# Cache copies from HBM to HBM: descriptors of 4 KB in place of 32 KB

**Profiler page.** The page is one execution under the profiler, slowest core; times in us unless marked ns, Lnnn a source line. Parts: engine busy times, 40 slices in busy tenths (PEclk is TensorE's granted clock), DMA queues, the critical chain, the costliest instruction groups (busy, mean ns, idle before and its releaser), DMA issues.

```text
span 376.2 us, 4858 instructions; the slowest of 8 cores (366.6 to 376.2 us)
## 1 busy us (share of the span) xinstructions
PE 324.8 (86%) x1839; PEld 243.7 (65%) x1839; DVE 275.6 (73%) x214; ACT 199.1 (53%) x231; POOL 160.4 (43%) x94
## 2 busy tenths in 40 slices
PE   0989879889599959999979987998898888988996
PEld 0878758768588859999957664554454444554553
DVE  0667796999969334373535545599889999999995
ACT  2223724577075166274175384475668567666760
POOL 1004459999630001001201003498548566656751
PEclk9999989999699969999989965799999999999999
DMA  6997974986499999999999999669999799999911
GB/s 154 310 343 251 276 257 156 256 301 241 180 233 178 184 254 237 158 192 198 155 246 170 246 292 318 237 236 309 345 287 336 236 302 346 310 330 330 371 61 30
DMA packets 16033, 92.67 MB, mean 246 GB/s; under 512 B 2054, under 2 KB 4295, under 8 KB 6186
## 3 DMA queue, kind: packets, MB, share of 16 engines
q1 hardware_dynamic: 14396, 89.47, 82.7%
q10 hardware_dynamic: 1102, 1.76, 2.0%
q0 software_dynamic: 512, 1.13, 1.3%
HBM read 91.22 MB, written 8.06 MB: 264 GB/s over the span
## 4 chain that ended last, share of the span: by engine, by line
PE 35%; DVE 28%; DMA 22%; issue 7%; ACT 3%; SPq 2%; ACTq 1%; DVEq 0%
DVE w_low L947 21%; DMA w_raw<-weights 10%; DMA w_raw_products<-weights 9%; PE ps L587 9%; PE ps L580 7%; PE ps L581 7%; DMA xn<-xt 4%; PE ps L533 3%; PE ps L553 2%; DVE c_all L1138 2%; PE ps L548 2%; PE ps L549 2%; DVE xn L966 1%; PE ps L679 1%; ACT w_high L743 1%
## 5 line engine op out<-in xcount | busy, mean ns | idle before, releaser
L947 DVE TENSOR_TENSOR w_low<-w_raw,w_high 128x1536 fp32r<-128x1536 f32 (+1 forms) x50 | 140.6, 2819 | 12.5 <-PE ps L553 5.3
L743 ACT ACTIVATE w_high<-w_raw 128x2048 fp32r<-128x2048 f32 x50 | 95.7, 1913 | 40.1 <-DMA w_raw<-weights 22.8
L1193 POOL TENSOR_TENSOR prod<-u,par 128x1024 f32<-128x1024 f32 (+1 forms) x16 | 47.8, 3021 | 40.7 <-DVE u L972 29.1
L548 PE MATMUL ps<-x_high,w_high 128*128 128x258 f32 x192 | 51.5, 302 | 4.1 <-ACT gate L765 4.1
L1223 POOL TENSOR_TENSOR w_low<-w_raw,w_high 128x512 fp32r<-128x512 f32 x28 | 43.8, 1577 | 18.3 <-PE ps L587 14.2
L549 PE MATMUL ps<-x_low,w_high 128*128 128x258 f32 x192 | 50.0, 295 | 0.0
L548 PEld LDWEIGHTS ps<-x_high,w_high 128*128 128x128 f32 x192 | 38.6, 201 | 4.9 <-ACT gate L765 4.3
L549 PEld LDWEIGHTS ps<-x_low,w_high 128*128 128x128 f32 x192 | 38.7, 201 | 0.3
L533 PE MATMUL ps<-xn,w_raw 128*128 128x158 f32 x224 | 33.6, 308 | 2.3 <-ACT glu_sig L779 1.2
L553 PE MATMUL ps<-x_high,w_low 128*128 128x258 f32 x192 | 29.2, 298 | 6.0 <-DVE w_low L947 6.0
L533 PEld LDWEIGHTS ps<-xn,w_raw 128*128 128x128 f32 x224 | 31.8, 195 | 3.7 <-issue 2.9
(11 more groups left out here) (175 smaller groups left out, 561.9 us busy)
## 6 DMA issues: line engine op xcount, KB each, us to landing
w_raw<-weights SPq DMA_DIRECT2D x57, 1024.0 KB, 8.0
w_raw_products<-weights SPq DMA_DIRECT2D x10, 1024.0 KB, 7.3
w_raw_x_low<-weights SPq DMA_DIRECT2D x8, 1024.0 KB, 7.5
xn<-xt SPq DMA_DIRECT2D x4, 516.0 KB, 9.7
k_copy<-cache_k SPq DMA_DIRECT2D x4, 512.0 KB, 30.9
v_copy<-cache_v SPq DMA_DIRECT2D x4, 512.0 KB, 33.6
k_copy<-cache_k SPq DMA_DIRECT2D x2, 511.0 KB, 16.0
v_copy<-cache_v SPq DMA_DIRECT2D x2, 511.0 KB, 25.3
```

Source lines behind the costliest of these rows:

```text
L548: pe.matmul(out, w_high[:, k, tile, :], x_high[:, x_set, k, :], start=k == 0, stop=False)
L743: act.activation(high[s % HIGH][:, :], raw[b][:, :], ACT.Copy).then_inc(high_done, 1)
L947: dve.tensor_tensor(low[s % LOW][:, 0:n], raw[RAW_BUFFER[c][0]][:, 0:n], high[s % HIGH][:, 0:n].bitcast(F32), ALU.subtract).then_inc(low_d ...
L1193: pool.tensor_tensor(prods[n % 2][:, :, t0:t0 + taps], windows(u[:, n, u0:u0 + OWN], taps), by_tap, ALU.mult).then_inc(prod_done, 1)
```

**Starting point.**

- time, median of 3: 378.84 us
- span of the profiled execution, slowest core: 376.2 us
- spans of the 8 cores: 366.6 to 376.2 us
- mean granted TensorE clock, die 0 / die 1: 0.963 / 0.963
- TensorE, VectorE, ScalarE, GpSimd busy: 86%, 73%, 53%, 43%
- bytes moved by DMA, mean rate: 92.67 MB, 246 GB/s
- DMA queue of SyncE: packets, MB: 14396, 89.47

**Computes.**

```python
def dilated_attention_sample(q, k_new, v_new, k_buf, v_buf, dilation, window):
    T = q.shape[1]
    Lb = k_buf.shape[1]
    kc = jnp.concatenate([k_buf, k_new], axis=1)
    vc = jnp.concatenate([v_buf, v_new], axis=1)
    ...
    keep = min(window, Lb + T)
    return o, lse.transpose(0, 2, 1), kc[:, -keep:], vc[:, -keep:]

def mixer_outputs(x, attn_outs, attn_lses, u_ext, gates, ...):
    alpha = jax.nn.softmax(jnp.stack(attn_lses, axis=0), axis=0)
    o = jnp.einsum('gbth,gbthe->bthe', alpha, jnp.stack(attn_outs, axis=0)).astype(x.dtype)
    a = o.reshape(B, T, ATTN_WIDTH) @ w_attn_out
    c = causal_dwconv(u_ext, conv_w, conv_b)
    c = jax.nn.silu(layernorm(c, conv_ln_g, conv_ln_b)) @ w_conv_out
    g_a, g_c = jnp.split(gates, 2, axis=-1)
    merged = jax.nn.sigmoid(g_a) * a + jax.nn.sigmoid(g_c) * c
    h = x + merged @ w_o
    hn = rmsnorm(h, norm2_g)
    return h + jnp.square(jax.nn.relu(hn @ w_ff1)) @ w_ff2
```

**Change tried.** Each of the 15 copies is issued with a bound of 4096 bytes on one descriptor, so it is cut into pieces of at most 4 KB. Bytes, source, destination, order and place in the queue are the same, and the weight loads are not touched.

```diff
 COPY_AT = KV_AT[0] + 7
+COPY_ROW = 4096
...
                 if COPY_AT <= c < COPY_AT + len(copies):
                     dst, src = copies[c - COPY_AT]
-                    sp.dma_start(dst, src).then_inc(copied, 16)
+                    sp.dma_start(dst, src, max_dma_last_dim=COPY_ROW).then_inc(copied, 16)
```

**Estimate beforehand.** The weight stream was taken to bound the kernel from about 100 to 220 us; a few us of queue won, 1 to 3 us of it reaching TensorE, gave 377 us, 8 times in 10 between 367 and 384 us.

**Effect.** Slower: a run takes 2.5% more time than it did.

| | before | with 4 KB descriptors |
|---|---|---|
| time, median | 379.73 us (377.53 to 381.2, 5 runs) | 390.96 us (386.89 to 394.96, 5 runs) |
| ratio | 1 | 1.0251, 95% interval 1.0174 to 1.0327 |
| span, slowest core of the profiled execution | 376.2 us (core 3) | 389.2 us (core 5) |
| span, mean of the 8 cores | 371.3 us | 381.0 us |

Two of the five runs with 4 KB descriptors were disturbed (one die longer than the other) and are left out of the ratio, which is why it is smaller than that of the two medians.

A forecast was written before the change was run, and what follows sets the result against it.

The forecast's parts named there:

- Where the kernel is bound: From about 100 to 220 us, where the copies travel, the weight stream bounds the kernel, with DMA engines always busy.
- The copies cost about 63 us of the queue: From 100 to 220 us the weights alone would take 57 us at 325 GB/s; the copies cost the other 63 us.
- The pieces win a few us of queue: Where copies travel, short pieces win a few us of queue, at most 22; most copy cost is HBM traffic, which stays.
- It spreads the copies that had fewer than sixteen pieces: The change was said to spread copies that had fewer than sixteen pieces over all engines; no size given.
- TensorE gets back 1 to 3 us: Of the queue time won, TensorE regains 1 to 3 us; its idle time in these stretches is 11.6 us.
- The way to the other side: Each short piece pays a fixed HBM write cost: 12 us of queue, about 6 reaching the chain, 385 us; slower: 0.22.

**Why the prediction was wrong.**

**Where the kernel is bound: right.** It was said that from about 100 to 220 us the weight stream sets the pace and that the copies travel in it. With 4 KB descriptors the weight load issued at 107.2 us took 31.4 us to land in place of 24.0. Over these 120 us the eight cores moved 195 GB/s in the mean in place of 211, which is 9.8 us more for the same bytes, and they ended 9.7 us later.

**"The copies cost about 63 us of the queue": about right.** In the trace of the kernel before, the copies' own packets took 34.3 us of the queue. The rest was in the weights: a weight packet took 593 ns while copies were under way and 397 ns otherwise, which over the 1854 packets among the copies is 22.7 us (196 ns times 1854 over 16 engines). Together that is 57 us.

**"The pieces win a few us of queue": the step that failed.** The sign was wrong. The same bytes in short pieces took 43.5 us of the queue in place of 34.3. The argument was that most of the copies' cost is HBM traffic, which stays. It left out that the same traffic can cost more or less by how it is cut and which pieces each engine gets, and the change alters both.

**"It spreads the copies that had fewer than sixteen pieces": wrong.** Every copy had sixteen pieces before; even the 116 KB one went as sixteen of 7424 bytes.

**"TensorE gets back 1 to 3 us": nothing came back.** The gain was bounded by TensorE's idle time and by a granted clock of 0.50 from 220 to 240 us. On the core of that reading the clock there did become 0.99, with a slower queue: it had fallen earlier, to 0.83 from 140 to 160 us where it had been 0.96. TensorE's idle time from 100 to 220 us rose from 9.4 to 14.2 us.

**The way to the other side had the right sign, was too small, and gave the wrong reason.** It had a fixed cost of each short piece, a fifth more for the copies, and half of that reaching the chain, for 385 us; measured were 391 us. No cost of being short was found. In a kernel that kept the change's short pieces, gave each engine its pieces in a row and cut the 511 KB copies to 4672 bytes, the time was that of before (ratio 1.0015, 0.9974 to 1.0056) with 17425 packets on the core against 17489.

**The main cause** is which pieces the cut makes and how it deals them to the engines, and not how many or how short they are. It has two parts, which about add up to the loss when each is made alone: 0.65% (0.21 to 1.09) and 1.64% (0.56 to 2.72), together 2.3% of the 2.5%. Which of the two is larger these intervals don't settle.

- One part is order, shown on the 512 KB copies. With one descriptor of 32 KB an engine reads and writes 32 KB in a row. Cut by the bound alone, 4096-byte packets took 406 ns; with each engine's eight pieces forced into a row they took 336 ns, and the median time was that of before (373.32 us against 373.43, four runs). With the engines left as far apart and 8 KB put from one of an engine's pieces to the next, the packets took 394 ns and the time rose by 1.16%.
- The other part is the length of the 511 KB copies' pieces. A bound of 4096 bytes cuts them to 4088 bytes, the largest length under it that divides 511 KB, and 4088 is not a multiple of 64. Only these four copies cut so cost 1.64%; cut to 4672 bytes, 73 times 64, 0.49%. With all pieces in a row, 4088 bytes cost 2.79%, and 4672 bytes 0.15%, which is no difference. From 108 to 140 us, where these copies travel, the three kernels with 4088-byte pieces moved 149 to 177 GB/s in the mean of the cores, and the eight other traced executions 199 to 214.

The traces don't show which engine took which piece. The Trainium skill ("DMA: Bandwidth & Descriptors", section "The descriptor swizzle") says that in a transfer to 128 partitions the first engine writes partitions 0 to 3 and 32 to 35, and that the queue of SyncE splits such a transfer in the same way. If the 128 pieces of a copy from HBM to HBM are dealt like those partitions, which no trace here shows, an engine of the changed kernel has two runs of 16 KB with a gap between them. The runs here agree in that forcing the pieces together took the packets from 406 to 336 ns.

On alignment, the Trainium skill ("DMA: Bandwidth & Descriptors", section "How a descriptor splits into AXI transactions") says that a descriptor is split into transactions of 256 bytes, each starting on a multiple of 256, so that one that starts elsewhere begins with a partly used one. By that rule nearly every 4088-byte piece of the 511 KB copies takes 17 transactions where an aligned one would take 16, an estimate from that page of 6% more. The 4672-byte pieces take 19 wherever they start on a multiple of 64. The runs agree in the direction and not in the size: the 4088-byte pieces ran at 9.6 bytes per ns against 12.9 and 13.0 for whole ones on the same chip, with the rest of the copies untouched, and the 4672-byte ones at 11.5.

What stays open is why pieces off 64 bytes cost so much where they adjoin. When pieces that had been harmless were shortened by four bytes at each end, so that they were off 64 bytes but no longer touched, the kernel lost only 0.50% (0.12 to 0.89%), less than the 1 to 3% that I had expected. That being off 64 bytes is what makes the 4088-byte pieces slow is thus argued and not shown: 4672 bytes also means seven longer pieces in place of eight. Against the number of pieces speak the 4096-byte ones, of which eight in a row cost no time that was seen.

**What to carry to other kernels.**

A bound on the descriptor's size is a change of address pattern, not only of size: look at what the bound divides each transfer into, and at how the rows are then dealt to the engines. If short descriptors are wanted, write the access pattern so that the outermost count is the number of engines and each engine's pieces are in a row, and choose a length that keeps them on multiples of 64 bytes: here, in a row, 4672 was free and 4088 was not. In a queue that is full, a slower copy can cost the kernel time even when nothing waits for the copy. Read that cost from the rate of the whole queue (211 to 195 GB/s here) and not from the copies' packets: each against whole copies on its own chip, 5.5 us more for them went with 0.65% of the time, 3.5 us more with 1.64%, and 2.8 us more with none that could be told.

**What the hardware showed that was not expected.**

- Copies from HBM to HBM ran at 25.6 bytes per ns and engine (16256 bytes in 634 ns) at about 95 and 103 us, on either side of a gap of 4 us in which the engines of core 3 moved nothing, and at 11.9 (32768 bytes in 2749 ns) later, where all the engines were full of weights and copies.
- A copy slows its neighbours in the queue: weight packets took 397 ns alone, 593 ns among whole copies, and 793 ns among the 4088-byte pieces in a row. There the time of the copies' packets had hardly grown (35.9 us of queue; 34.3 in the kernel before, on another chip) and the kernel was 2.8% slower, so the copies' own packet times would have misled. In the changed kernel itself it was otherwise: its weight packets among the copies took 570 ns.
- The same kernel took 379.7, 373.4, 374.6 and 379.5 us on the four chips, a spread of 1.7%, as large as most of the effects here; only ratios on one chip could tell them.
